# Recurrence of an RWKV-7 layer: block substitution on VectorE, and other ScalarE and TensorE orders in a period

## What was changed

The substitution moves from GpSimd to VectorE (`SPLIT = 0`): behind the state update in a context period, ahead of it in a latent one. GpSimd keeps the copy that begins Z. ScalarE copies only G ahead of the 32-merge and F behind it, in another order, and the 64-merge waits for fewer of those copies; in context periods the exponentials go ahead of W. `exps` waits for the scans alone, no longer for the rates. On TensorE the low-rank products of a context period go between the last merge product and U.

```diff
-        def eliminate(eng, n):
+        def eliminate(eng, n, js):
             done = 2 * (NB - 1) * n
-            for j in range(NB - 1):
+            for j in js:
...
# GpSimd
-                eliminate(pool, n)
+                eliminate(pool, n, range(SPLIT))
...
# ScalarE
             def exps(n):
-                act.wait_ge(x_r, n + 1)
+                act.wait_ge(x_s, 17 * (n + 1))
...
                 act.wait_ge(zc_r, n + 1)
-                act.wait_ge(ztc_r, n + 1)
                 if n:
-                    act.wait_ge(u_mm, 2 * n)
-                for q in range(4):
-                    act.copy(F[rows(q), :, NB * q:NB * q + NB], ZTc[rows(q), :, :]).then_inc(fg_r, 1)
+                    act.wait_ge(m3_mm, n)
                 for q in range(2):
-                    act.copy(G[rows(q), :, NB * q:NB * q + NB], Zc[rows(q), :, :]).then_inc(fg_r, 1)
+                    act.copy(G[rows(q), :, NB * q:NB * q + NB], Zc[rows(q), :, :]).then_inc(g_r, 1)
                 act.wait_ge(m1_mm, n + 1)
                 act.copy(T1a, by_slot(2, NB)).then_inc(m1_ev, 1)
...
+                if n:
+                    act.wait_ge(u_mm, 2 * n)
                 act.wait_ge(m2_mm, n + 1)
                 mid = by_slot(3, NB)
-                for q, dst in ((0, F[rows(0), :, 32:64]), (1, G[rows(1), :, 0:32]), (2, F[rows(2), :, 96:128])):
-                    act.copy(dst, mid[rows(q), :, :]).then_inc(m2_ev, 1)
+                for q, dst_ in ((1, G[rows(1), :, 0:32]), (2, F[rows(2), :, 96:128]), (0, F[rows(0), :, 32:64])):
+                    act.copy(dst_, mid[rows(q), :, :]).then_inc(m2_ev, 1)
+                act.wait_ge(ztc_r, n + 1)
+                for q in (2, 3, 0, 1):
+                    act.copy(F[rows(q), :, NB * q:NB * q + NB], ZTc[rows(q), :, :]).then_inc(f_r, 1)
...
                 act.copy(T1b[64:128, :, :], by_slot(2, 64)[64:128, :, :]).then_inc(m3_ev, 1)
+                if not lat(n):
+                    exps(n + 2)
                 act.wait_ge(w_mm, n + 1)
                 act.copy(W, psum[:, 0:1024]).then_inc(w_ev, 1)
                 act.wait_ge(m4_mm, n + 1)
                 act.copy(F[0:64, :, 64:128], by_slot(2, 64)[0:64, :, :]).then_inc(m4_ev, 1)
-                if n + 2 < NI:
+                if lat(n) and n + 2 < NI:
                     exps(n + 2)
...
# VectorE
             def blocks_in(n):
-                dve.wait_ge(el, 2 * (NB - 1) * (n + 1))
+                dve.wait_ge(z0_r, n + 1)
+                dve.wait_ge(lc_r, n + 1)
+                if n or SPLIT:
+                    dve.wait_ge(el, 2 * (NB - 1) * n + 2 * SPLIT)
+                eliminate(dve, n, range(SPLIT, NB - 1))
...
+                if lat(n) and n + 1 < NI:
+                    blocks_in(n + 1)
                 if n < LAST0:
                     dve.wait_ge(s_mm, n + 1)
...
-                if n + 1 < NI:
+                if not lat(n):
                     blocks_in(n + 1)
...
# TensorE
-                pe.wait_ge(fg_r, 6 * (n + 1))
-                pe.wait_ge(m2_ev, 3 * (n + 1))
+                pe.wait_ge(g_r, 2 * (n + 1))
+                pe.wait_ge(m2_ev, 3 * n + 2)
                 for h in range(HEADS):
                     mm = pe.matmul(at64(2, hi, h), Nn[lo, h, 64:128], G[lo, h, :], start=True, stop=True)
...
                 pe.wait_ge(m3_ev, n + 1)
+                pe.wait_ge(m2_ev, 3 * (n + 1))
+                pe.wait_ge(f_r, 4 * (n + 1))
...
+                else:
+                    pe.wait_ge(bk_tok, 2 * n + 2)
+                    low_rank(n + 3, 0, 4)
+                    low_rank(n + 3, 1, 6)
...
                     if lat(n + 2):
                         bonus_sums()
-                    pe.wait_ge(bk_tok, 2 * n + 2)
-                    low_rank(n + 3, 0, 4)
                     next_state()
-                    low_rank(n + 3, 1, 6)
```

More of the change, by code:

```diff
@@ L29 @@
 NB = 32
+SPLIT = 0
 def bc(ap, dim, shape):
@@ L231, in build @@
         g2_in, hsel = sem("g2_in"), sem("half_selector")
-        z_mm, z_sig, x_r, e_r = map(sem, ("low_rank_done", "low_rank_sigmoid", "log_decay_sums", "decay_exps"))
+        z_mm, z_sig, x_s, x_r, e_r = map(sem, (
+            "low_rank_done", "low_rank_sigmoid", "log_decay_scans", "rates_done", "decay_exps"))
         til_r, prod_r, bon_mm, bon_ev = map(sem, ("tilde_ready", "bonus_prod", "bonus_done", "bonus_added"))
@@ L240, in build @@
             "n_pairs_done", "n_pairs_out", "blocks_by_head", "inverse_begun", "eliminated", "block_inverse", "block_inverse_T"))
-        f_zero, fg_r = sem("factors_zeroed"), sem("factors_placed")
+        f_zero, g_r, f_r = sem("factors_zeroed"), sem("factors32_placed"), sem("factors64_placed")
         m1_mm, m1_ev, m2_mm, m2_ev, m3_mm, m3_ev, m4_mm, m4_ev = map(sem, (
@@ L1015, in sums @@
                     dve.wait_ge(til_r, tilded(n))
-                send_step(dve.memset(X[:, :, P // 2:P // 2 + 1], 0.0))
+                dve.memset(X[:, :, P // 2:P // 2 + 1], 0.0).then_inc(x_s, 1)
                 for m in range(KT):
                     after, until = X[:, m, P // 2 + 1:P + 1], X[:, m, 0:P // 2]
-                    send_step(dve.tensor_tensor_scan(after, ones[:, 0:P // 2], sig[:, m, P // 2:P], 0.0, ALU.mult, ALU.add))
-                    send_step(dve.tensor_tensor_scan(until[:, ::-1], ones[:, 0:P // 2], sig[:, m, 0:P // 2][:, ::-1], 0.0,
-                                                     ALU.mult, ALU.subtract))
+                    dve.tensor_tensor_scan(after, ones[:, 0:P // 2], sig[:, m, P // 2:P], 0.0, ALU.mult, ALU.add).then_inc(x_s, 1)
+                    dve.tensor_tensor_scan(until[:, ::-1], ones[:, 0:P // 2], sig[:, m, 0:P // 2][:, ::-1], 0.0,
+                                           ALU.mult, ALU.subtract).then_inc(x_s, 1)
                 if n >= 2:
@@ L1030, in sums @@
                     dve.wait_ge(dst, steps[0])
+                    dve.wait_ge(x_s, 17 * (n + 1))
                     dve.tensor_tensor(sig, KTn, rT[:, :, tok], ALU.mult).then_inc(prod_r, 1)
@@ L1065, in blocks_in @@
             def blocks_in(n):
-                dve.wait_ge(el, 2 * (NB - 1) * (n + 1))
+                dve.wait_ge(z0_r, n + 1)
[3 more added lines that the diff above has]
+                eliminate(dve, n, range(SPLIT, NB - 1))
                 if n:
-                    dve.wait_ge(fg_r, 6 * n)
+                    dve.wait_ge(g_r, 2 * n)
+                    dve.wait_ge(f_r, 4 * n)
                     dve.wait_ge(m2_mm, n)
```

## The program it belongs to

```python
def wkv_scan(decay, k, v, kk, a, r, s0, reverse):
    # S_t = S_{t-1} (diag(w_t) - kk_t^T (kk_t * a_t)) + v_t k_t^T ;  y_t = S_t r_t
    def step(s, inp):
        w_t, k_t, v_t, kk_t, a_t = inp[:5]
        sa = jnp.einsum('bhvk,bhk->bhv', s, kk_t)
        s = (s * w_t[:, :, None, :] - sa[..., None] * (kk_t * a_t)[:, :, None, :]
             + v_t[..., None] * k_t[:, :, None, :])
        return s, None if r is None else jnp.einsum('bhvk,bhk->bhv', s, inp[5])
...
for d in range(2):                       # both directions
    w_log = -softplus(-(w0[d] + tanh(xw @ w1[d]) @ w2[d])) - 0.5
    a = sigmoid(a0[d] + (xa @ a1[d]) @ a2[d])
    yc, s_ctx = wkv_scan(... context, from zero, r is None ...)
    yl, _ = wkv_scan(... latents, from s_ctx ...)
```

## The kernel as it stood

| | |
|---|---|
| median of three runs | 1582.9 us (1568.57 to 1582.99) |
| profiled execution, its own time | 1572.89 us |
| profiled execution, span | 1571.2 us |
| mean granted TensorE clock | 0.895 |
| PE busy | 1394.5 us (89%) |
| DVE busy | 402.6 us (26%) |
| ACT busy | 369.9 us (24%) |
| POOL busy | 224.5 us (14%) |
| chain that ended last | PE 75%, DMA 7%, DVE 6%, ACT 5%, issue 3%, POOL 2% |

### Profiler output for the unedited kernel

The page is one execution under the profiler, slowest core; times in us unless marked ns, Lnnn a source line. Parts: engine busy times, 40 slices in busy tenths (PEclk is TensorE's granted clock), DMA queues, the critical chain, the costliest instruction groups (busy, mean ns, idle before and its releaser), DMA issues.

```text
span 1571.2 us, 24153 instructions
## 1 busy us (share of the span) xinstructions
PE 1394.5 (89%) x10578; PEld 926.9 (59%) x10578; DVE 402.6 (26%) x746; ACT 369.9 (24%) x614; POOL 224.5 (14%) x537
## 2 busy tenths in 40 slices
PE   6799899889888898879999986999999978999996
PEld 4354448878888898664445443486447865444543
DVE  2404441364555625350000001110141041000002
ACT  3112233563454322031111110121110022111111
POOL 1000067076753550000000000000000000000000
PEclk9899799685689988869999997999975989999998
DMA  9962011000000300657899997993494525899991
GB/s 334 321 237 92 0 54 55 2 3 1 3 2 3 130 20 2 236 192 266 319 392 393 396 396 298 350 369 113 140 399 158 184 107 193 341 372 393 393 396 77
DMA packets 140733, 319.30 MB, mean 203 GB/s; under 512 B 6945, under 2 KB 8273, under 8 KB 140257
## 3 DMA queue, kind: packets, MB, share of 16 engines
q1 hardware_dynamic: 140146, 317.75, 54.9%
q0 software_dynamic: 64, 0.07, 0.1%
q10 hardware_dynamic: 432, 0.14, 0.0%
HBM read 316.90 MB, written 1.05 MB: 202 GB/s over the span
## 4 chain that ended last, share of the span: by engine, by line
PE 75%; DMA 7%; DVE 6%; ACT 5%; issue 3%; POOL 2%; SPq 2%; ACTq 0%; DVEq 0%; POOLq 0%
PE psum L1820 13%; PE psum L1350 11%; PE psum L1832 7%; DMA arena<-in_ex_w_down 5%; PE psum L1454 4%; PE psum L1925 4%; PE psum L1887 4%; PE psum L1539 3%; PE psum L1796 3%; PE psum L1804 3%; PE psum L1365 2%; PE psum L1684 2%; SPq L408 1%; PE psum L1384 1%; PE psum L1546 1%
## 5 line engine op out<-in xcount | busy, mean ns | idle before, releaser
L1820 PE MATMUL psum<-arena 128*64 128x512 f32 x1088 | 240.8, 600 | 16.2 <-DMA arena<-in_ex_w_down 13.4
L1350 PE MATMUL psum<-arena 128*128 128x512 f32 (+1 forms) x560 | 188.4, 498 | 1.4 <-DVE arena L1145 1.4
L1820 PEld LDWEIGHTS psum<-arena 128*64 128x64 f32 x1088 | 77.8, 138 | 169.4 <-issue 152.4
L1350 PEld LDWEIGHTS psum<-arena 128*128 128x128 f32 x560 | 108.6, 195 | 76.6 <-issue 68.0
L1832 PE MATMUL psum<-arena 128*64 128x512 f32 x544 | 123.7, 607 | 15.7 <-ACT arena L801 10.7
L329 POOL TENSOR_TENSOR arena<-arena 128x126 f32<-128x126 f32 (+22 forms) x248 | 101.1, 407 | 93.0 <-DVE arena L1063 74.2
L332 POOL TENSOR_TENSOR arena<-arena 128x126 f32<-128x126 f32 (+22 forms) x248 | 106.7, 430 | 19.4
L1286 DVE TENSOR_TENSOR arena<-arena,psum 128x512 f32<-128x512 f32 x17 | 11.7, 687 | 351.3 <-PE psum L1820 351.3
L1832 PEld LDWEIGHTS psum<-arena 128*64 128x64 f32 x544 | 45.6, 140 | 82.9 <-issue 82.9
L1796 PEld LDWEIGHTS psum<-arena 128*128 128x128 f32 x544 | 62.0, 192 | 14.0 <-issue 11.4
L1454 PE MATMUL psum<-arena 128*128 128x512 f32 x128 | 59.1, 616 | 11.1 <-DVE arena L956 11.1
(11 more groups left out here) (279 smaller groups left out, 1707.5 us busy)
## 6 DMA issues: line engine op xcount, KB each, us to landing
arena<-in_ex_w_up SPq DMA_DIRECT2D x34, 2048.0 KB, 18.2
arena<-in_ex_w_down SPq DMA_DIRECT2D x34, 2048.0 KB, 19.0
arena<-in_ex_w_gate SPq DMA_DIRECT2D x34, 2048.0 KB, 14.9
arena<-in_w_mod SPq DMA_DIRECT2D x24, 2048.0 KB, 12.1
arena<-in_sg_w_in SPq DMA_DIRECT2D x8, 2048.0 KB, 19.9
arena<-in_sg_w_out SPq DMA_DIRECT2D x4, 2048.0 KB, 21.2
arena<-in_rw_wk SPq DMA_DIRECT2D x2, 2048.0 KB, 20.8
arena<-in_rw_wv SPq DMA_DIRECT2D x2, 2048.0 KB, 8.3
```

Of the source, the lines that this page charges most:

```text
L1350: mm = pe.matmul(dest, lhs(i), rhs(i), start=(i == 0), stop=(i == k - 1))
L1820: mm = pe.matmul(bank(4 + j)[SLOTS * e:SLOTS * e + SLOTS, :], xs[:, k, SLOTS * e:SLOTS * e + SLOTS], w[2 * j + e][:, FFN * k:FFN * k + FFN ...
```

## A guess before measuring

The prediction took the kernel to be bound by a chain passing once through every recurrence period; context +40, latent +18, orders -8 and clock +20 made +70, forecasting 1650 us, range 1605 to 1695.

## Timing with the edit

The edit cost 4.8% of the run time.

| | before | after |
|---|---|---|
| median of four runs | 1575.7 us | 1654.1 us |
| ratio | | 1.048, interval 1.036 to 1.060 |
| profiled execution, its own time / span | 1572.9 / 1571.2 us | 1647.1 / 1645.2 us |
| TensorE busy over the span | 1394.5 us | 1393.8 us |
| VectorE / GpSimd busy | 402.6 / 224.5 us | 509.5 / 16.7 us |

The kernel is slower by 4.8%, inside the range of the prediction. TensorE is busy just as long as before, so the whole difference between the two profiled executions, 74 us, is TensorE standing idle. Equal busy time does not mean that nothing happened to the clock: the experiments show two opposite effects on it that cancel.

A forecast was written before the change was run, and what follows sets the result against it.

The forecast's parts named there:

- Length of the substitution: On VectorE, 62 operations holding 5,700 elements a partition: 62 x 0.2 + 5.7, some 18 us.
- Four context periods at +10 us each: Substitution behind the state update; state product to first merge copy about 22 us where it was 11: +40 in all.
- Three transitions from one latent period to the next at +6 us each: Substitution ahead of the state update and y addition, behind the tilde products: +18 us in all.
- New orders at -8 us: Shorter copy order and low-rank products beside the merge give back perhaps 1 us more in each period.
- Lost clock at +20 us: With a 14 us wait in every context period, periods that ran at 2.4 GHz begin at 1.2.
- sum of +70 us: Total of +40 context, +18 latent, -8 orders and +20 clock; behind the recurrence everything only shifts.

## Afterwards

### Why the prediction came out right, and which of its steps were wrong

The main cause of the slowdown is the substitution on VectorE: it is a serial piece of 18 us that stands between one period's state product and the next period's products, where it used to run on GpSimd beside TensorE. With all else of the change kept and the substitution back on GpSimd the kernel took 1542.6 us instead of 1654.1; in the kernel before, moving the substitution alone took it from 1575.1 to 1682.3 us. Of the 104.5 us by which the recurrence is longer in the first pair, 78.6 are TensorE idle and 25.9 are the same instructions at a lower clock. The rest of the change makes the kernel faster by about 30 us, which hides part of the loss.

- **Length of the substitution: right.** The prediction estimated 18 us from 62 x 0.2 us and 1 ns an element. In the profile after it ran from 298.08 to 316.07 us, its operations at 256 and 257 ns on average. The Trainium skill, VectorE: DVE Perf Modes, section on the TRN2 errata, gives (N + 151)/0.96 ns for an fp32 operation of two tensors; with the mean of 92 elements that makes an estimate of 253 ns, and the trace agrees. For GpSimd the prediction took the busy time, 26 us; with the gaps between operations one substitution lasted 27 to 33 us there (316.67 to 348.34 in the first period), still beside TensorE.
- **Four context periods at +10 us each: right.** From the start of the state update to the end of the first merge copy it is now 22 to 23 us in each of the four (297.47 to 319.39 in the first), where it was 9 to 12. TensorE waited 51.8 us in all for the transposed inverse, and 13.1 us of waits for ScalarE's copies went away: 39 us net.
- **Three transitions from one latent period to the next at +6 us each: wrong, too small.** TensorE waits 12.2, 17.7 and 12.5 us there, together 42.4 instead of 18. With only these three on VectorE the kernel took 1587.0 us, 44 us over the version with none (51 by the ratios to the kernel before). The prediction showed no working for its 6 us. What it took too lightly is how little work TensorE has left: VectorE begins the substitution only behind the tilde products, at 520 us, when TensorE has finished the state product, and until the y addition is done at 541 us TensorE is busy for only 6.8 us. In the next transition it has even less. There the pair products, with which TensorE begins a period, followed the y product at once before, and now wait 17.7 us; the kernel before, then after:

```profile
536.74 2.00 PE L1526 MATMUL psum<-arena 64*32 64x64 f32 x173
```

```profile
602.54 3.03 PE L1540 MATMUL psum<-arena 64*32 64x64 f32 x170 [17.70 <-DVE arena L1141]
```

- **New orders at -8 us: wrong, because it counted only the waits.** The step gave 1 us a period beyond the four F copies of 0.62 us that were already taken off in the context periods, so about 18 us in all by an estimate from its own terms. The orders are worth 32.5 us without the substitution and 28.2 with it. The step left out that they also keep the clock up: with the substitution on GpSimd they shorten the recurrence by 30.5 us, from 345.9 to 315.4, and 26.8 of these are TensorE busy time for the same instructions. The low-rank products, which were part of that step, contribute nothing that the runs show: with these put back too the kernel took 1542.2 us.
- **Lost clock at +20 us: right for the substitution, wrong for the change as a whole.** With the orders held fixed, the move adds 17.4 us of TensorE busy time on the old orders (324.7 against 307.3) and 25.9 on the new, and with TensorE kept busy during the context waits the kernel took 24.4 us less. But the new orders take the same amount off, so that before and after stand at 307.3 and 306.4 us: the term of +20 is -1 in the change as made. The prediction also misread its own sample, a 64-merge that took 3.65 us and so ran at 1.2 GHz, as coming behind a wait for GpSimd. TensorE waited only 0.33 us there for the inverse, and 3.12 us for ScalarE's copies, which is the gap that the new order removes. The kernel before:

```profile
349.14 1.20 PE L1631 MATMUL psum<-arena 32*32 32x32 f32 x64 [0.33 <-DVE arena L1071]
354.48 0.18 PE L1642 MATMUL psum<-arena 32*32 32x32 f32 x1 [3.12 <-ACT arena L755]
357.66 3.65 PE L1658 MATMUL psum<-arena 64*64 64x64 f32 x32 [0.37 <-ACT arena L762]
```

Between before and after, TensorE's idle time in the recurrence grew by 74.9 us (39 in the context periods, 42 in the latent transitions, 6 less elsewhere) and its busy time fell by 1. The sum of +70 us (measured 78 by the medians, 74 by the profiled executions) therefore stands on two errors in opposite directions: latent waits 24 us too small, and a clock loss 21 us too large, since the new orders give back what the substitution takes. That the sum came so close is partly luck; the direction and the main cause were rightly foreseen.

How the new order keeps the clock up is visible in period 0. First, in the kernel before, a stretch in which TensorE was busy 1.7 of 4 us because it waited for ScalarE's copies, and the 28 us behind it; then the kernel after, where G goes first. Columns as in the other stretches: length, busy times of PE, PEld, DVE, ACT, POOL, granted clock.

```profile
276.00:280.00 4.00, 1.73 (x96) 1.75 (x96) 1.89 (x11) 2.97 (x5) 0.00 (x0) 0.68 0.02 4
280.00:308.00 28.00, 26.75 (x189) 25.57 (x185) 8.25 (x15) 12.90 (x19) 0.00 (x0) 0.50 0.00 1
```

```profile
276.00:280.00 4.00, 3.65 (x114) 3.40 (x102) 3.86 (x18) 3.45 (x7) 0.00 (x0) 1.00 0.01 4
280.00:288.00 8.00, 7.90 (x100) 7.50 (x97) 3.59 (x5) 7.84 (x9) 0.00 (x0) 1.00 0.01 2
```

Before, the gap was followed by 28 us at 1.2 GHz (0.50) although TensorE was busy almost throughout. After, TensorE waits for under half a microsecond at this place, the stretch goes on at 2.4 GHz, and U starts at 288.8 instead of 297.6 us. The gain does not last: in the 8.7 us from 288.8 the clock reads 0.63 there too, although TensorE is busy for 8.6 of them. The Trainium skill, TensorE: Matmul & The Clock Gate, Part 1, says that the throttled state is the default and activity releases it, not the reverse. The run with filled waits agrees, since more work in the same wait raised the clock to 1.00 and shortened the kernel; the 28 us at 0.50 with TensorE busy for 26.8 of them show that here activity alone did not bring the clock back soon.

### What to carry to other kernels

A serial piece on a slow engine that runs beside the bottleneck can be better than a faster version on an engine whose program order puts it between two critical steps. Here 27 to 33 us a time on GpSimd made TensorE wait 0.3 us in all for the inverse in the kernel before (8.6 us with the new orders), and 18 us a time on VectorE cost 107 to 111 us over seven transitions. When a change consists of several parts, price each by a run with the others held; here a gain of about 30 us lay beside a loss of 110, and dropping the one part turns +4.8% into -1.9%. A gap in TensorE's stream cost more than its own length here wherever the granted clock behind it read 0.50, so look at the granted clock behind each wait, not at the wait alone.

### What was unexpected of the hardware

The clock can be slow to come back: in period 0 of the kernel before, the granted clock stayed at 0.50 for 28 us with TensorE 96% busy. It is not always so long. In the next period of the same kernel the clock read 0.51 and 0.50 from 332 to 340 us, 0.71 in the 4 us behind, and then 1.00 again. What decides between the two is not shown by these runs.

GpSimd operations stretch beside VectorE. Two neighbouring ones on equal shapes, from the timeline of the kernel before, with VectorE's product of two tensors running beside the second:

```profile
326.04 0.40 POOL L329 TENSOR_TENSOR arena<-arena 128x120 f32<-128x120 f32 x1
326.51 1.26 POOL L332 TENSOR_TENSOR arena<-arena 128x120 f32<-128x120 f32 x1
```

```profile
326.08 1.44 DVE L1027 TENSOR_TENSOR arena<-arena 128x1024 f32<-128x1024 f32 x1
```

The GpSimd operation took 1.26 us instead of 0.40, and the VectorE product 1.44 us where the same one takes 1.22 with GpSimd idle. The Trainium skill, SBUF — State Buffer, section on the two sides of SBUF, describes the shared port pair as an exclusive lock held for a whole instruction; these durations agree roughly: the GpSimd operation began at 326.51 us and ended at 327.77, 0.25 us behind the VectorE product. This does not turn the comparison: the kernel with the new orders and the substitution on GpSimd was still 111 us faster than with it on VectorE.
